# Reordering the three products of a split-format matmul so that two with the same stationary block stand side by side

## Chip, cores and metric

The kernel runs on one core of one Trainium2 chip. The metric is the device time of one execution in microseconds, as the median of several runs; beside it stands one execution taken by the hardware profiler. Engines are named as in the profile: PE (TensorE matmuls), PEld (TensorE loads of the stationary block), DVE (VectorE), ACT (ScalarE), POOL (GpSimd), SP (SyncE, which issues most transfers).

## What is computed

One inference step of a two-layer hybrid decoder trunk for 256 prompt tokens and 8 sample tokens (264 columns in all). Each layer has a Mamba-2 SSD mixer and an RG-LRU mixer behind a common input projection, an output projection, and a channel mixer: a dense SwiGLU in layer 0, eight experts with top-2 routing in layer 1.

```
hn = rmsnorm(x, ln_mix[l]);  proj = hn @ w_in[l]
x  = x + concatenate([y_ssd, y_lru]) @ w_out[l]          # out projection
hn = rmsnorm(x, ln_ffn[l])
l == 0:  x = x + (silu(hn @ w_gate) * (hn @ w_up)) @ w_down          # FFN, 2816 wide
l == 1:  for e in range(8):                                          # experts, 3584 wide
             x = x + gate[:, e] * ((silu(hn @ wg[e]) * (hn @ wu[e])) @ wd[e])
```

All data are float32.

## The kernel before

**Split format.** The input projections multiply plain float32. The out projections, the FFN and the experts use a reduced float32 type (fp32r) instead: each operand is split into a high part (a rounded copy) and a low part (what is left of it), and a product is the sum of three matmuls, high times high, low times high and high times low, gathered in one PSUM bank. ACT writes the high part of a weight tile (`w_hi`, `fw_hi`, line 1425 is its helper), DVE the low part (`w_lo`, `fw_lo`, line 1812 is its helper). `mm(out, lhsT, rhs)` at line 893 records every matmul: `lhsT` is the stationary block (128 by 128, loaded into the array), `rhs` is what streams past it.

**Dense part** (`split_product`, line 921). A unit of weights is 1 MB, 8 blocks of 128 rows by 256 columns (for the FFN's down projection 11 blocks by 128 columns). Here the weight block is stationary and the 264 columns of activations stream. There are 16 products of 8 blocks per half and layer in the out projection, 44 in the FFN's gate and up, and 16 of 11 blocks in its down projection: 784 products of three matmuls. A call first runs over its blocks with weight-high and weight-low in turn against the high activations (`x_hi`), then once more over the blocks with weight-high against the low activations (`x_lo`). For the first output tile of each group the calls pass `hi_ready` and `lo_ready`, which wait block by block until the activation parts are written; all others pass neither.

**Experts** (`product`, line 1289). Activations are gathered in slots: 128 rows per expert, of which the 128-column blocks `xg_hi`, `xg_lo` (gate and up) and `at_hi`, `at_lo` (down) are stationary, while 512 columns of weights stream. `gate_or_up` makes 8 products per unit pair, over half `h` and block `k`. `down` makes 8 as well, by row block `k` and output half `h`, `h` being the inner loop, so that `h` = 0 and `h` = 1 use the same activation block one after the other (`by_half`, in the last step of the last expert, turns these two loops round). A job is one expert: 7 steps of gate, transposes of the step before, up, down of the step before, and one `scatter` of two matmuls in four of the steps. The stream is 42 units of 1 MB per job, through a ring of 6 slots (`wring`) filled by SP and 3 slots of split parts. All of it is run by hardware loops, PE's over 7 jobs, and a last job written out.

What sets the order on PE is the text alone: the engine goes through its own program, with semaphore waits for filled weight parts (`lo_ready`, `flo_ready`), emptied banks (`evac`) and activation parts. The last matmul of a product group signals that its slot or bank is done (`split_used`, `full`, `half_used`, `down_done`).

```
for i, (x, w) in enumerate(((a_hi, w_hi), (a_lo, w_hi), (a_hi, w_lo))):   # line 1291
    ins = mm(out, x, w[slot][:, cols], start=start and i == 0, stop=stop and i == 2)
```

Of the kernel before, what the change touches and what calls it, by code (L numbers as in the profile page):

```python
# [34 lines left out]
T = TP + NB  # L35
# [221 lines left out]
def trunk(nc, a, o):  # L257

    with ExitStack() as ctx:
# [3 lines left out]
        def sem(name):  # L263
            return ctx.enter_context(nc.semaphore(name))
# [215 lines left out]
        w_hi, w_lo = ([split_places[f"w_{part}{i}"] for i in range(SPLITS)] for part in ("hi", "lo"))  # L480
# [77 lines left out]
        hi_ready = sem("hi_ready")  # L558
        lo_ready = sem("lo_ready")
# [25 lines left out]
        def fill(*name):  # L585
            return PLAN.where[name]
# [290 lines left out]
        def _(pe):  # L877
            def begin(*name):

                b, n = fill(*name)  # L880
                if n:
                    pe.wait_ge(evac[b], n)
                return bank[b]
# [8 lines left out]
            def mm(out, lhsT, rhs, start=True, stop=True):  # L892
                return nc.tensor.matmul(out, lhsT, rhs, start=start, stop=stop)  # L893

            def flip(out, in_):
                k = in_.shape[0]
                return nc.tensor.transpose(out, in_, ident[0:k, 0:k])  # L897
# [23 lines left out]
            def split_product(out, j, k0, k_tiles, x_hi, x_lo, col0, hi_ready=None, lo_ready=None):  # L921


                _, _, row0, kn, _, _, cols = UNITS[SPLIT[j]]
                pe.wait_ge(flo_ready, j + 1)
                hi, lo = (p[:, 0:kn * cols].rearrange("p (k n) -> p k n", k=kn)[:, :, col0:col0 + P]
                          for p in fw[j % FSLOTS])
                for kk in range(kn):
                    if hi_ready:
                        hi_ready(k0 + kk)  # L930
                    mm(out[:, 0:T], hi[:, kk], x_hi[:, row0 + kk], start=k0 + kk == 0, stop=False)
                    mm(out[:, 0:T], lo[:, kk], x_hi[:, row0 + kk], start=False, stop=False)
                for kk in range(kn):
                    if lo_ready:
                        lo_ready(k0 + kk)
                    ins = mm(out[:, 0:T], hi[:, kk], x_lo[:, row0 + kk], start=False, stop=k0 + kk == k_tiles - 1)
                return ins

# [119 lines left out]
            def add_square(m):  # L1058

                pe.wait_ge(sq_ready, m + 1)  # L1060
                return mm(squared[:, 0:T], mean_d[:, :], sq[:, m], start=m == 0, stop=m == KD - 1)

            for m in range(KD):
                out = begin("x", m)
                for t in range(3):
                    n = P if t < 2 else NB
                    ins = flip(out[:, t * P:t * P + n], x_in[0:n, t, m * P:(m + 1) * P])
# [4 lines left out]
            for m in range(KD - SQUARES_BEHIND, KD):  # L1072
                ins = add_square(m)
            done(ins, "ln_mix", 0)
            pe.wait_ge(consts_ready, 8)
            for l in range(LAYERS):
# [7 lines left out]
                for m in range(XBC):  # L1084
                    project(("xbc", l, m), l, m, "xbc", lambda k: hn[:, k], KD, normed(m == 0, 16 * l))
                    if m == DT_AT:
                        out = begin("dt", l)
                        pe.wait_ge(wdt_landed, 16 * (l + 1))
                        for k in range(KD):
                            ins = mm(out[0:HEADS, 0:T], w_dt[:, k, :], hn[:, k], start=k == 0, stop=k == KD - 1)  # L1090
# [5 lines left out]
                for m in range(XT):  # L1096
                    project(("xl", l, m), l, m, "xl", lambda k: hn[:, k], KD)
                    if m == 1:
                        pe.wait_ge(xc_ready, 13 * l + 13)
                        for c in range(NC):  # L1100
                            for h in range(2):
                                out = begin("xtok", l, c, h)
                                for i in range(4):
                                    ins = flip(out[:, i * P:(i + 1) * P], xc[:, 4 * h + i, c * Q:(c + 1) * Q])
# [3 lines left out]
                    if m == 3:  # L1108
                        out = begin("btok", l)
                        for c in range(NC):  # L1110
                            for g in range(GROUPS):
                                i = 2 * c + g
                                ins = flip(out[:, i * P:(i + 1) * P], xc[:, XT + g, c * Q:(c + 1) * Q])
                        done(ins, "btok", l)
                    if m == 4:
                        out = begin("cb", l)
                        for c in range(NC):
                            for g in range(GROUPS):
                                i = 2 * c + g
                                ins = mm(out[:, i * P:(i + 1) * P], xc[:, XT + g, c * Q:(c + 1) * Q],  # L1120
                                         xc[:, XT + 2 + g, c * Q:(c + 1) * Q])
                        done(ins, "cb", l)
                    if m == 5:
# [4 lines left out]
                        for c in range(NC):  # L1128
                            for g in range(GROUPS):
                                out = begin("state", l, c, g)  # L1130
# [8 lines left out]
                for m in range(XT):  # L1139
                    project(("gate", l, m), l, m, "gate", lambda k: hn[:, k], KD)  # L1140
                    out = begin("cum", l, m)
                    pe.wait_ge(cum_ready, l + 1)
                    for i in range(2):
                        h = 2 * m + i
                        for part in range(2):
                            ins = mm(out[:, i * TP:(i + 1) * TP], head_id[:, h:h + 1].to_broadcast([HEADS, P]),
                                     cum_parts[:, part, :], start=part == 0, stop=part == 1)
                    done(ins, "cum", l, m)
                    if m == 0:
                        for i in range(2):  # L1150
                            out = begin("final", l, i)
                            evacuated("state", l, 1, i)
                            for q in range(4):
                                ins = flip(out[:, q * P:(q + 1) * P], htf[:, (4 * i + q) * P:(4 * i + q + 1) * P])
                            done(ins, "final", l, i)
                        for g in range(GROUPS):
                            out = begin("inter", l, g)
# [4 lines left out]
                    for mt in gates_at(m):  # L1162
                        evacuated("xl", l, mt)
                        for i, kind in enumerate(("ga", "gx")):
                            out = begin(kind, l, mt)
# [8 lines left out]
                for m in range(XT):  # L1174
# [3 lines left out]
                    if m == LRU_AT:  # L1178

                        pe.wait_ge(h_ready, l + 1)  # L1180
                        for i in range(2):
                            out = begin("hrows", l, i)
                            for q in range(4):
                                ins = flip(out[0:9, q * P:(q + 1) * P], th[:, 4 * i + q, TP - 1:T])
                            done(ins, "hrows", l, i)
                        out = begin("ysam", l)
                        pe.wait_ge(sum_ready, STATE_CHUNKS * (l + 1))
                        heads = ident[:, :].rearrange("p (b m i) -> p i m b", b=NB, i=2)
                        for i in range(2):
                            ins = mm(out[i * HD:(i + 1) * HD, 0:XT * NB], sam_y[:, :], heads[:, i])  # L1190
# [7 lines left out]
                for q, (pair, lru) in enumerate(OUT_ORDER):  # L1198
                    if q == 1:
                        ssd_norm(1)  # L1200
                    for m in (2 * pair, 2 * pair + 1):
                        if l == 1 and m == KD - 1 and not lru:
                            for k in (4, 5):
                                logits(k)
                                token_rows(k)
                        out = begin("out", l, m) if lru else bank[fill("out", l, m)[0]]
                        first = m == 0
                        ins = split_product(
                            out, OUT[l][q], XT * (1 - lru), 2 * XT, mix_hi, mix_lo, m % 2 * P,
                            (lambda k: pe.wait_ge(mix_hi_ready, 16 * l + k + 1)) if first else None,  # L1210
                            (lambda k: pe.wait_ge(mix_lo_ready, 16 * l + k + 1)) if first else None)
                        if not lru:
                            done(ins, "out", l, m)
                    if lru:
                        ins.then_inc(half_used, 1)
                    if l == 1 and OUT_ORDER[q] == (1, 0):
                        for k in (0, 1):
                            logits(k)
                    if l == 1 and OUT_ORDER[q] == (3, 1):
                        for k in (2, 3):  # L1220
                            logits(k)
                        for k in range(4):
                            token_rows(k)
# [6 lines left out]
                if l == 0:  # L1230
                    for m in range(0, FT, 2):
                        for q, kind in enumerate(("fg", "fu")):
                            for i in range(2):
                                first = m + i == 0 and q == 0
                                ready = (lambda k: pe.wait_ge(hn_lo_ready, k + 1)) if first else None
                                hi = (lambda k: pe.wait_ge(hn_hi_ready, k + 1)) if first else None
                                done(split_product(begin(kind, m + i), FFN[m + q], 0, KD, hn_hi, hn_lo, i * P, hi, ready),
                                     kind, m + i)
                                if first:
                                    ln_ffn()  # L1240
                    for m in range(KD):
                        out = begin("fd", m)
                        for half in range(2):
                            ins = split_product(out, FFN[FT + 2 * m + half], FT // 2 * half, FT, hid_hi, hid_lo, 0,
                                                (lambda k: pe.wait_ge(hid_hi_ready, k + 1)) if m == 0 else None,
                                                (lambda k: pe.wait_ge(hid_lo_ready, k + 1)) if m == 0 else None)
                            if half == 0:
                                ins.then_inc(half_used, 1)
                        done(ins, "fd", m)
# [11 lines left out]
            out = begin("rank")  # L1261
            pe.wait_ge(picks_ready, 1)
            for t in range(3):
                terms = [(ones, i) for i in range(t)] + ([(before, t)] if t < 2 else [])
                for n, (w, i) in enumerate(terms):
                    ins = mm(out[:, t * NE:(t + 1) * NE], w[:, :], picked[:, i, :],
                             start=n == 0, stop=n == len(terms) - 1)
# [20 lines left out]

            def product(out, a_hi, a_lo, slot, cols, start, stop):

                for i, (x, w) in enumerate(((a_hi, w_hi), (a_lo, w_hi), (a_hi, w_lo))):
                    ins = mm(out, x, w[slot][:, cols], start=start and i == 0, stop=stop and i == 2)
                return ins

# [1098 lines left out]
```

## Time and profile before

| what | value |
|---|---|
| median of 3 runs | 1751.48 us (1751.04 to 1752.41) |
| the profiled execution's own time | 1749.19 us |
| its span in the trace | 1747.4 us |
| PE busy | 1695.6 us, 97% of the span, 8992 matmuls |
| PEld busy | 1431.5 us, 82%, 8992 loads |
| DVE busy | 1341.6 us, 77% |
| ACT busy | 1075.5 us, 62% |
| granted TensorE clock, mean | 0.996 |
| FFN | about 257 to 460 us |
| experts | about 713 to 1735 us |

A matmul's busy time in this profile overlaps that of its neighbours, since the next one starts before the modelled end of the one before. How fast PE works is therefore read from start to start: from the timeline, or from pieces of the chain of waits, which give a length and a number of matmuls.

### The profile page before, as it was taken

What the parts mean: (1) busy time and instruction counts of PE and PEld (TensorE: products, weight loads), DVE (VectorE), ACT (ScalarE), POOL (GpSimd) and SP (SyncE); (2) the same over time, 40 slices, a digit from 0 to 9 for tenths busy, and PEclk for the clock granted to TensorE, in tenths of its full rate; (3) what the DMA queues carried; (4) which work ended last, traced back from release to release, by engine and by line L of the source; (5) the groups of instructions that cost most, each with busy time, mean ns of one, the idle gap of its engine ahead of it and who ended that gap; (6) DMA issues with size and microseconds to landing.
All of it is one profiled execution on the core that took longest, in us unless ns stands there. A gap on an engine that the chain in (4) does not pass through costs nothing.

```text
span 1747.4 us, 24094 instructions
## 1 busy us (share of the span) xinstructions
PE 1695.6 (97%) x8992; PEld 1431.5 (82%) x8992; DVE 1341.6 (77%) x1307; ACT 1075.5 (62%) x1087; POOL 112.2 (6%) x117
## 2 busy tenths in 40 slices
PE   7999999999999999899999999999999999999996
PEld 5877899999787789788788788788788788787885
DVE  3678666664357766788888888888988888888886
ACT  2538544443243854767776776776766767776775
POOL 2054000000105400000000000000000000000000
PEclk9999999999999999999999999999999999999999
DMA  8455355546545535599899899899999999998992
GB/s 255 145 191 185 122 169 159 180 141 178 179 143 173 201 126 170 209 366 353 324 359 353 326 359 352 326 356 340 339 358 321 354 362 324 351 361 306 373 361 106
DMA packets 257159, 465.51 MB, mean 266 GB/s; under 512 B 8492, under 2 KB 108196, under 8 KB 257056
## 3 DMA queue, kind: packets, MB, share of 16 engines
q1 hardware_dynamic: 250736, 443.28, 73.3%
q0 software_dynamic: 6064, 20.19, 3.4%
q8 instruction: 46, 0.75, 0.2%
q10 hardware_dynamic: 288, 1.08, 0.2%
q14 instruction: 25, 0.20, 0.0%
HBM read 453.70 MB, written 11.15 MB: 266 GB/s over the span
## 4 chain that ended last, share of the span: by engine, by line
PE 85%; DVE 7%; ACT 5%; issue 2%; POOL 0%; DVEq 0%; ACTq 0%; POOLq 0%
PE bank L893 83%; PE bank L897 2%; ACT arena L1425 2%; DVE arena L1809 2%; DVE w_lo L1812 1%; ACT w_hi L1425 1%; ACT bank L1425 1%; DVE moe_rows L1809 1%; DVE fw_lo L1812 1%; ACT fw_hi L1425 1%; DVE cs_t L1812 0%; DVE arena L1812 0%; DVE ysb_lo L1809 0%; ACT rs L1425 0%; DVE rs L1859 0%
## 5 line engine op out<-in xcount | busy, mean ns | idle before, releaser
L1812 DVE TENSOR_TENSOR w_lo<-wring,w_hi 128x2048 fp32r<-128x2048 f32 x336 | 768.3, 2290 | 108.9 <-ACT w_hi L1425 108.2
L1425 ACT ACTIVATE w_hi<-wring 128x2048 fp32r<-128x2048 f32 x336 | 643.8, 1918 | 250.2 <-PE bank L893 250.2
L893 PE MATMUL bank<-w_hi,xg_hi 128*128 128x512 f32 x896 | 357.4, 399 | 13.6 <-DVE w_lo L1812 12.1
L893 PE MATMUL bank<-w_hi,xg_lo 128*128 128x512 f32 x896 | 352.7, 394 | 0.0
L893 PE MATMUL bank<-w_lo,xg_hi 128*128 128x512 f32 x896 | 352.7, 394 | 0.0
L893 PE MATMUL bank<-hn,wring 128*128 128x264 f32 x1152 | 267.4, 390 | 8.5 <-DVE hn L1809 6.4
L893 PEld LDWEIGHTS bank<-hn,wring 128*128 128x128 f32 x1152 | 217.5, 191 | 49.6 <-issue 9.4
L893 PEld LDWEIGHTS bank<-w_hi,xg_hi 128*128 128x128 f32 x896 | 168.4, 188 | 54.1 <-DVE w_lo L1812 13.7
L893 PEld LDWEIGHTS bank<-w_lo,xg_hi 128*128 128x128 f32 x896 | 168.3, 188 | 38.0
L893 PEld LDWEIGHTS bank<-w_hi,xg_lo 128*128 128x128 f32 x896 | 168.6, 188 | 36.3
L893 PE MATMUL bank<-w_hi,at_hi 128*128 128x512 f32 x448 | 177.6, 396 | 1.8 <-DVE at_lo L1812 1.8
L1812 DVE TENSOR_TENSOR fw_lo<-wring,fw_hi 128x2048 fp32r<-128x2048 f32 (+1 forms) x54 | 113.1, 2095 | 84.1 <-ACT fw_hi L1425 84.1
L893 PE MATMUL bank<-w_lo,at_hi 128*128 128x512 f32 x448 | 176.2, 393 | 0.0
L893 PE MATMUL bank<-w_hi,at_lo 128*128 128x512 f32 x448 | 175.2, 391 | 0.0
L1425 ACT ACTIVATE fw_hi<-wring 128x2048 fp32r<-128x2048 f32 (+1 forms) x54 | 94.8, 1756 | 124.6 <-PE bank L893 124.6
L1425 ACT ACTIVATE arena<-bank 128x11 f32<-128x11 f32 (+4 forms) x96 | 31.8, 347 | 146.5 <-PE bank L893 146.4
L1809 DVE SCALAR_TENSOR_TENSOR arena<-bank,par,arena 128x255 f32<-128x255 f32 (+2 forms) x120 | 57.6, 480 | 63.5 <-ACT arena L1425 60.5
L893 PEld LDWEIGHTS bank<-w_hi,at_hi 128*128 128x128 f32 x448 | 84.1, 188 | 20.6 <-DVE at_lo L1812 2.0
L893 PEld LDWEIGHTS bank<-w_lo,at_hi 128*128 128x128 f32 x448 | 84.1, 188 | 20.0
L893 PEld LDWEIGHTS bank<-w_hi,at_lo 128*128 128x128 f32 x448 | 84.4, 188 | 19.4
L893 PE MATMUL bank<-hn_hi,fw_hi 128*128 128x264 f32 x352 | 87.9, 286 | 2.1 <-DVE xT L1812 2.1
L893 PE MATMUL bank<-hn_hi,fw_lo 128*128 128x264 f32 x352 | 87.8, 285 | 0.0
(265 smaller groups left out, 2041.7 us busy)
## 6 DMA issues: line engine op xcount, KB each, us to landing
wring<-in_moe_w_gate SPq DMA_DIRECT2D x112, 1024.0 KB, 5.3
wring<-in_moe_w_up SPq DMA_DIRECT2D x112, 1024.0 KB, 5.3
wring<-in_moe_w_down SPq DMA_DIRECT2D x112, 1024.0 KB, 5.2
wring<-in_w_in SPq DMA_DIRECT2D x36, 1024.0 KB, 5.4
wring<-in_w_out SPq DMA_DIRECT2D x16, 1024.0 KB, 5.2
wring<-in_ffn_w_gate SPq DMA_DIRECT2D x11, 1024.0 KB, 5.5
wring<-in_ffn_w_up SPq DMA_DIRECT2D x11, 1024.0 KB, 5.5
wring<-in_ffn_w_down SPq DMA_DIRECT2D x16, 704.0 KB, 4.7
```

The source lines that it names most:

```text
L893: return nc.tensor.matmul(out, lhsT, rhs, start=start, stop=stop)
L897: return nc.tensor.transpose(out, in_, ident[0:k, 0:k])
L1425: return nc.scalar.activation(out, in_, fn, **kw)
L1809: return V.scalar_tensor_tensor(out=out, in0=in0, scalar=scalar, in1=in1, op0=op0, op1=op1)
L1812: return V.tensor_tensor(out, in0, in1, op)
```

## The change

Both edits change only the order in which the three matmuls of a product are issued. In the experts low activation times high weights now comes first, then high times high and high times low, which share their stationary block. In `split_product` every call without `hi_ready` and `lo_ready` now goes over its blocks once: low weight times high activation, high times high, high weight times low activation; here the last two share the stationary weight block. Calls with the two waits keep their order. No matmul, wait, transfer, tile or instruction on another engine is added or taken away; the sums gather in another order.

```diff
@@ split_product
+                if not lo_ready:
+                    for kk in range(kn):
+                        k = row0 + kk
+                        mm(out[:, 0:T], lo[:, kk], x_hi[:, k], start=k0 + kk == 0, stop=False)
+                        mm(out[:, 0:T], hi[:, kk], x_hi[:, k], start=False, stop=False)
+                        ins = mm(out[:, 0:T], hi[:, kk], x_lo[:, k], start=False, stop=k0 + kk == k_tiles - 1)
+                    return ins
                 for kk in range(kn):
-                    if hi_ready:
-                        hi_ready(k0 + kk)
+                    hi_ready(k0 + kk)
                     mm(out[:, 0:T], hi[:, kk], x_hi[:, row0 + kk], start=k0 + kk == 0, stop=False)
                     mm(out[:, 0:T], lo[:, kk], x_hi[:, row0 + kk], start=False, stop=False)
                 for kk in range(kn):
-                    if lo_ready:
-                        lo_ready(k0 + kk)
+                    lo_ready(k0 + kk)
                     ins = mm(out[:, 0:T], hi[:, kk], x_lo[:, row0 + kk], start=False, stop=k0 + kk == k_tiles - 1)
                 return ins
@@ product
-                for i, (x, w) in enumerate(((a_hi, w_hi), (a_lo, w_hi), (a_hi, w_lo))):
+                for i, (x, w) in enumerate(((a_lo, w_hi), (a_hi, w_hi), (a_hi, w_lo))):
```

In the rows below a name reads output<-streamed,stationary. PE, the first down products of a step in the experts' loop, before; banks 4 and 5 take the two output halves:

```order
L893 MATMUL bank4<-w_hi2,at_hi 128x512
L893 MATMUL bank4<-w_hi2,at_lo 128x512
L893 MATMUL bank4<-w_lo2,at_hi 128x512
L893 MATMUL bank5<-w_hi2,at_hi 128x512
L893 MATMUL bank5<-w_hi2,at_lo 128x512
L893 MATMUL bank5<-w_lo2,at_hi 128x512
```

The third and the fourth row already use one and the same stationary block of `at_hi`. The same place now:

```order
L893 MATMUL bank4<-w_hi2,at_lo 128x512
L893 MATMUL bank4<-w_hi2,at_hi 128x512
L893 MATMUL bank4<-w_lo2,at_hi 128x512
L893 MATMUL bank5<-w_hi2,at_lo 128x512
L893 MATMUL bank5<-w_hi2,at_hi 128x512
L893 MATMUL bank5<-w_lo2,at_hi 128x512
```

The shared block has moved into each product (rows two and three, five and six), and the pair across the two banks is gone.

PE, the out projection's second output tile in layer 0, before, the first five rows and the last of its product (the names here are output<-streamed activation,stationary weight):

```order
L893 MATMUL bank<-mix_hi,fw_hi 128x264
L893 MATMUL bank<-mix_hi,fw_lo 128x264
L893 MATMUL bank<-mix_hi,fw_hi 128x264
L893 MATMUL bank<-mix_hi,fw_lo 128x264
...
L893 MATMUL bank<-mix_lo,fw_hi 128x264 x8
```

And now:

```order
L893 MATMUL bank<-mix_hi,fw_lo 128x264
L893 MATMUL bank<-mix_hi,fw_hi 128x264
L893 MATMUL bank<-mix_lo,fw_hi 128x264
L893 MATMUL bank<-mix_hi,fw_lo 128x264
L893 MATMUL bank<-mix_hi,fw_hi 128x264
L893 MATMUL bank<-mix_lo,fw_hi 128x264
```

The eight matmuls against `mix_lo` have moved from the end of the call to a place behind each high-high matmul.

## Rows read from the trace of the kernel before

**Rows 1.** The page: busy time, granted clock by slices, chain by engine.

```profile
PE 1695.6 (97%) x8992; PEld 1431.5 (82%) x8992; DVE 1341.6 (77%) x1307; ACT 1075.5 (62%) x1087; POOL 112.2 (6%) x117
...
PEclk9999999999999999999999999999999999999999
...
PE 85%; DVE 7%; ACT 5%; issue 2%; POOL 0%; DVEq 0%; ACTq 0%; POOLq 0%
```

**Rows 2.** Busy time by stretch: window, busy us by engine, PEclk, DMA share, GB/s.

```profile
257.00:391.00 134.00, 133.76 (x1071) 133.25 (x1072) 83.86 (x112) 57.86 (x70) 0.00 (x0) 0.99 0.51 156
391.00:456.00 65.00, 65.00 (x534) 64.97 (x533) 29.30 (x28) 23.53 (x24) 0.00 (x0) 1.00 0.69 205
713.00:1733.00 1020.00, 1006.13 (x4608) 822.48 (x4609) 889.98 (x599) 730.91 (x494) 0.00 (x0) 1.00 0.94 338
```

**Rows 3.** Groups of instructions: count, busy us, mean ns, idle before and releaser.

```profile
L1812 DVE TENSOR_TENSOR w_lo<-wring,w_hi 128x2048 fp32r<-128x2048 f32 x336 | 768.3, 2290 | 108.9 <-ACT w_hi L1425 108.2
L1425 ACT ACTIVATE w_hi<-wring 128x2048 fp32r<-128x2048 f32 x336 | 643.8, 1918 | 250.2 <-PE bank L893 250.2
L893 PE MATMUL bank<-w_hi,xg_hi 128*128 128x512 f32 x896 | 357.4, 399 | 13.6 <-DVE w_lo L1812 12.1
...
L893 PEld LDWEIGHTS bank<-w_hi,at_hi 128*128 128x128 f32 x448 | 84.1, 188 | 20.6 <-DVE at_lo L1812 2.0
L893 PEld LDWEIGHTS bank<-w_lo,at_hi 128*128 128x128 f32 x448 | 84.1, 188 | 20.0
```

**Rows 4.** Pieces of the chain that ended last: start us, length us, matmuls.

```profile
257.24 202.20 PE bank L893 x1616
...
732.94 17.14 PE bank L893 x74
```

**Rows 5.** What PE waited for from 740 us on: total us, times, longest.

```profile
PE bank L893 <- DVE w_lo L1812: 9.6, 7, 1.4
```

**Rows 6.** What SP's DMA queue waited for: total us, times, longest.

```profile
SPq L706 <- DVE w_lo L1812: 833.7, 330, 18.0
```

**Rows 7.** Timeline of PE, an up projection, eleven gaps long: start us, us.

```profile
1185.95 0.39 PE L893 MATMUL bank<-w_hi,xg_lo 128*128 128x512 f32 x1
...
1188.50 0.40 PE L893 MATMUL bank<-w_hi,xg_hi 128*128 128x512 f32 x1
```

**Rows 8.** Timeline of PE, the down projection behind it, in part.

```profile
1191.54 0.39 PE L893 MATMUL bank<-w_hi,at_lo 128*128 128x512 f32 x1
1191.77 0.39 PE L893 MATMUL bank<-w_lo,at_hi 128*128 128x512 f32 x1
1192.00 0.39 PE L893 MATMUL bank<-w_hi,at_hi 128*128 128x512 f32 x1
...
1192.69 0.40 PE L893 MATMUL bank<-w_hi,at_hi 128*128 128x512 f32 x1
1192.93 0.40 PE L893 MATMUL bank<-w_hi,at_lo 128*128 128x512 f32 x1
...
1194.09 0.40 PE L893 MATMUL bank<-w_hi,at_hi 128*128 128x512 f32 x1
```

**Rows 9.** Timeline of PEld, the loads in the same place.

```profile
1191.77 0.19 PEld L893 LDWEIGHTS bank<-w_hi,at_hi 128*128 128x128 f32 x1
1192.00 0.19 PEld L893 LDWEIGHTS bank<-w_hi,at_lo 128*128 128x128 f32 x1
```

**Rows 10.** Timeline of PE, a scatter and the gate projection behind it.

```profile
1179.28 0.40 PE L893 MATMUL bank<-ysb_hi,sct 128*128 128x512 f32 x1
1179.51 0.39 PE L893 MATMUL bank<-ysb_lo,sct 128*128 128x512 f32 x1
1179.73 0.39 PE L893 MATMUL bank<-w_hi,xg_hi 128*128 128x512 f32 x1
```

**Rows 11.** Timeline of PE, second half of a gate projection.

```profile
1183.69 0.39 PE L893 MATMUL bank<-w_lo,xg_hi 128*128 128x512 f32 x1
...
1184.83 0.39 PE L893 MATMUL bank<-w_hi,xg_lo 128*128 128x512 f32 x1
```

## Prediction, made before the result was known

> **What bounds the kernel now.** I read the page's busy shares first [rows 1]: PE is busy 97% of the span, its clock stands at the full level (2.4 GHz) in all forty slices, and the chain that ended last runs over PE for 85%. So time is to be had or lost only where PE's own stream gets shorter or longer. The stretches [rows 2] say the same for the two parts that the change touches: in the FFN PE is busy 133.8 of 134 us and 65.0 of 65; in the experts 1006 of 1020, with DVE at 890, ACT at 731 and transfers at 338 GB/s. Then I looked for anything else close to the bound. PE waits only 9.6 us for low weight parts in the whole expert stage [rows 5], while ACT sits 250 us waiting for PE to free a slot [rows 3], and SP holds its transfers for 834 us until DVE has read a slot [rows 6]. Both sides wait for PE, none for long the other way.
>
> A matmul's busy time (394 to 399 ns) overlaps its neighbours', so I take the gap from start to start. The experts' clean pieces hold 74 matmuls in 17.14 us, the FFN's one piece 1616 in 202.20 us [rows 4]: 17.14 / 74 = 231.6 ns for 512 columns, 202.20 / 1616 = 125.1 ns for 264. The difference of 106.5 ns over 248 columns is 0.4294 ns a column; 264 of them are 113.4 ns, and 125.1 - 113.4 = 11.7 ns stay for each matmul whatever its width. These 11.7 ns are all that could depend on the stationary block. Every load lasts 188 ns [rows 3], but it starts with the matmul before (at 1191.77 both) [rows 8, 9] and lies beside it.
>
> **What the change does, by number.** Experts: 8 jobs x 7 steps x 24 = 1344 products, each with one pair that shares its stationary block now. The kernel before had pairs too, between the two output halves of `down`: 4 in each of 56 steps less the 4 of the last step, 220. Dense: 784 products, less those that keep their order (2 layers x 16 in the out projection, 8 in the first gate tile, 22 in the first down tile, 62 in all), 722. Net new pairs: 1344 - 220 + 722 = 1846. Nothing is removed: the built program has as many weight loads as matmuls, and as many of each as before. Everything rests on what a load costs when it brings the block that is in the array already, and on what reordering does to the gaps of all 4032 + 2166 reordered matmuls.
>
> **The price of a pair.** The trace of before shows such pairs, because `down` had them. The first sight: a pair's second load is there and lasts as long as any (188 ns, in `w_hi,at_hi` and `w_lo,at_hi` alike, 448 of each) [rows 3]; in the timeline the load of `at_hi` at 1191.77 brings the block that the matmul just started also uses, and takes 0.19 us like the next [rows 9]. The second sight is better, as it counts time. An up projection has no pair; the down projection behind it has two in its first twelve gaps (1191.77 to 1192.00 is one). Eleven gaps take 1188.50 - 1185.95 = 2.55 us in the one [rows 7] and 1194.09 - 1191.54 = 2.55 us in the other [rows 8]. Two pairs made no difference that 10 ns would show, so at most 5 ns a pair. I take 0. The bounds are the nearest rows on either side. Below: a pair that costs none of the fixed part saves 11.7 ns, 1846 x 11.7 = 21.6 us. Above: the second matmul of a scatter shares its block with the first and starts 0.23 us after it, the next, with a new block, 0.22 us after that [rows 10]; ten ns more for the shared block, 1846 x 10 = 18.5 us. Neither reading is alone enough, since single gaps lie between 0.22 and 0.24 us anywhere [rows 8, 10].
>
> The Trainium skill, TensorE: Matmul & The Clock Gate, "Back-to-back issue gap", puts a warm gap of N columns at N / 2.4 + 2.5 ns, so 215.8 ns for 512 and 112.5 ns for 264. By that rule the gaps read here are 15.8 and 12.6 ns too long, and if the load's turn were to blame and a pair escaped it, the sum would be 1124 x 15.8 + 722 x 12.6 = 26.9 us less, an estimate, 1722 us in profile time. The rows speak against it: the pairs that stood in `down` did not escape.
>
> **The rest of the change costs nothing, and here is its cover.** In the dense calls the low activations (`x_lo`) are needed at once and no longer after 16 matmuls (16 x 125 ns = 2.0 us). Only calls without waits changed, and each stands behind a call of its group that waited for all blocks, so nothing is late; if that cover were gone, each of the few groups would stall by 2 us at most. Low weights come first in the dense calls, but the wait ahead of the call is for high and low together. In the experts `a_lo` comes first, and both bank and activation parts have been waited for before the group. The signals that free a slot or bank hang on the last matmul as before, so DVE, ACT and SP get them after the same count of matmuls. Were PE to gain 22 us in all, DVE would be busy 890 of about 1000 us and late rather seldom. The queue of no other engine is passed.
>
> **The sum.** Loads removed 0; pairs 1846 x 0 = 0; waits 0. Profiled execution: 1749.2 - 0 = 1749.2 us, its own time. The median of the runs shown is 2.3 us above it, so the forecast is 1751.5 us. A measurement of this kernel can tell about 0.2% (3.5 us) from no change, which is 0.56 ns on each reordered matmul: a fine threshold, and why the chance of "same" is not higher.
>
> **Rivals.**
>
> *The pair starts sooner.* For it: 11.7 ns of each gap are not streaming, and the block is there already. Against it: rows 7 and 8. At half the fixed part it gives 1846 x 5.9 = 10.9 us, 1740.6; at all of it 1729.9. Chance 0.11.
>
> *The pair collides (the slower side).* While a matmul streams, the load for the next one reads the same block that the array was just filled from, and the second matmul starts later. Its place is the second matmul of each pair in the experts and the dense part. For it: the scatter's 0.23 against 0.22 us [rows 10]. Against it: rows 7 and 8. At half of the bound, 5 ns, it gives 1846 x 5 = 9.2 us, 1760.7. It decides from 3.5 / 1846 = 1.9 ns a pair. Chance 0.12.
>
> *The gaps shift as a whole.* The gap is not the same everywhere: in the second half of a gate projection five gaps take 1.14 us, 228 ns each [rows 11], in the down projection eleven take 2.55, 231.8 each [rows 8], with one of 0.24 us in between. Whether a stretch runs at the one or at the other pace may depend on which block is loaded beside which stream, and the change deals these anew. For it: kinds of matmul that are alike in form have these different gaps. Against it: rows 7 and 8 agree although blocks, banks and slots differ, which speaks for a place in the program, and places do not move. If the experts all went at the fast pace: 4032 x 3.6 = 14.5 us, 1737.0; at a third of that 1746.7. If they lost what they could gain in that third, 1756.3. Chance 0.23, of which 0.14 on the fast side, for there the rows show more room.
>
> That the change doesn't do what it says is the forecast itself: pairs side by side, and no load saved.
>
> **The numbers.** Forecast 0.54; pair sooner 0.11; pair collides 0.12; shift 0.14 faster and 0.09 slower. Faster by over 0.2%: 0.11 + 0.14 = 0.25. Within: 0.54. Slower: 0.12 + 0.09 = 0.21. For the range I take in the pair at half its gain (1740.6) and the collision at 5 ns (1760.7), widened by the spread of the runs: 1740 to 1761. Left out are a pair free of all fixed cost, the experts wholly at the fast pace, and a collision near 10 ns, together under 0.2.
>
> **What would show it.** Right: 8992 loads, each 188 ns; pieces of 74 matmuls at 17.14 us within 0.04; the FFN's long piece at 202.2 us within 0.8; ACT's wait for PE near 250 us. Wrong towards faster: fewer loads than matmuls, or gaps in the pair under 0.225 us, pieces of 74 near 17.0 or below. Wrong towards slower: gaps in the pair at 0.235 us or more with the others unchanged (collision), or all gaps moved (shift). If the pieces hold their length and the time moves all the same, the cause lies in a wait, first of all PE's for `w_lo`, and the argument from the stream was wrong.

## The result, and the profile after

The changed kernel takes 1747.49 us (median of 12 runs, 1743.39 to 1750.40), the kernel before in the same comparison 1750.43 us (12 runs). The ratio is 0.9981, 95% interval 0.9972 to 0.9989: faster by 0.19%, small, but clear of no change. The forecast was no change.

The page of the changed kernel, the lines that answer to [rows 1, 3]:

```profile
PE 1689.3 (97%) x8992; PEld 1426.6 (82%) x8992; DVE 1341.7 (77%) x1307; ACT 1075.4 (62%) x1087; POOL 112.4 (6%) x117
...
L1817 DVE TENSOR_TENSOR w_lo<-wring,w_hi 128x2048 fp32r<-128x2048 f32 x336 | 768.4, 2291 | 108.9 <-ACT w_hi L1430 108.2
L1430 ACT ACTIVATE w_hi<-wring 128x2048 fp32r<-128x2048 f32 x336 | 643.8, 1918 | 250.3 <-PE bank L893 250.2
L893 PE MATMUL bank<-w_hi,xg_lo 128*128 128x512 f32 x896 | 357.3, 399 | 13.7 <-DVE w_lo L1817 12.1
...
L893 PEld LDWEIGHTS bank<-w_lo,at_hi 128*128 128x128 f32 x448 | 84.1, 188 | 20.1
L893 PEld LDWEIGHTS bank<-w_hi,at_hi 128*128 128x128 f32 x448 | 84.4, 188 | 19.4
```

Nothing was removed: 8992 loads for 8992 matmuls, 188 ns each, the second of a pair (the last row but one, whose block the high-high matmul ahead of it has used) like any other. ACT's wait for PE is 250.2 us as before, to the tenth.

The chain of waits of the changed kernel (start us, length us, matmuls), and the one piece of before that the rows ahead of the prediction did not show:

```profile
254.35 200.93 PE bank L893 x1616
458.29 39.70 PE bank L893 x176
...
726.93 17.14 PE bank L893 x74
```

```profile
462.45 41.39 PE bank L893 x176
```

A piece of the experts has kept its 17.14 us [rows 4]. The FFN's piece is 200.93 us where it was 202.20. And a piece that the change does not touch, the first 176 matmuls of layer 1, is 39.70 us where it was 41.39.

The down projection of an expert step, in the timeline of the changed kernel, against [rows 8]:

```profile
1185.49 0.39 PE L893 MATMUL bank<-w_hi,at_hi 128*128 128x512 f32 x1
1185.72 0.39 PE L893 MATMUL bank<-w_lo,at_hi 128*128 128x512 f32 x1
1185.96 0.39 PE L893 MATMUL bank<-w_hi,at_lo 128*128 128x512 f32 x1
...
1188.04 0.40 PE L893 MATMUL bank<-w_hi,at_lo 128*128 128x512 f32 x1
```

From 1185.49 to 1188.04 there are eleven gaps and 2.55 us, as in both projections of before. Added up from start to start, the 4032 matmuls of the experts take 952.32 us before and 952.45 us after.

**Where the 5.8 us between the two spans (1747.4 and 1741.6) are**, by the starts of each stage's first matmul: 2.5 ahead of PE's first projection and 0.1 in the mixer of layer 0, all of it ahead of the first changed instruction; 0.2 in the first out projection; 1.1 in gate and up; 0.1 in the FFN's down projection; 1.6 in layer 1's mixer, which is unchanged; 0.3 in the second out projection; 0.1 lost in the experts and 0.1 behind them. Counted call by call, 1.85 us stand where the change is, all in the dense calls. The rest had to be told apart from chance.

### The profile page after: what moved, and what is told of

It reads as the page before. It is cut to its first block, busy times and chain, and to the rows that moved or that the text cites. A ratio compares the mean times of both kernels' runs of the same rounds, so it can differ in the third digit from the quotient of the medians.

```text
span 1741.6 us, 24094 instructions
## 1 busy us (share of the span) xinstructions
PE 1689.3 (97%) x8992; PEld 1426.6 (82%) x8992; DVE 1341.7 (77%) x1307; ACT 1075.4 (62%) x1087; POOL 112.4 (6%) x117
## 4 chain that ended last, share of the span: by engine, by line
PE 85%; DVE 7%; ACT 5%; issue 2%; POOL 0%; DVEq 0%; ACTq 0%; POOLq 0%
PE bank L893 83%; PE bank L897 2%; ACT arena L1430 2%; DVE arena L1814 2%; DVE w_lo L1817 1%; ACT w_hi L1430 1%; ACT bank L1430 1%; DVE moe_rows L1814 1%; DVE fw_lo L1817 1%; ACT fw_hi L1430 1%; DVE cs_t L1817 0%; DVE arena L1817 0%; DVE ysb_lo L1814 0%; ACT rs L1430 0%; DVE rs L1864 0%
## 5 line engine op out<-in xcount | busy, mean ns | idle before, releaser
L1430 ACT ACTIVATE w_hi<-wring 128x2048 fp32r<-128x2048 f32 x336 | 643.8, 1918 | 250.3 <-PE bank L893 250.2
L893 PE MATMUL bank<-w_hi,xg_lo 128*128 128x512 f32 x896 | 357.3, 399 | 13.7 <-DVE w_lo L1817 12.1
L893 PE MATMUL bank<-w_hi,xg_hi 128*128 128x512 f32 x896 | 352.8, 394 | 0.0
L893 PE MATMUL bank<-hn_hi,fw_hi 128*128 128x264 f32 x352 | 100.1, 285 | 2.1 <-DVE xT L1817 2.1
L893 PE MATMUL bank<-hn_hi,fw_lo 128*128 128x264 f32 x352 | 100.4, 286 | 0.0
```

Of the source, the lines that this page charges most:

```text
L1430: return nc.scalar.activation(out, in_, fn, **kw)
```

## The experiments

**Which edit.** `control` is the kernel before; `experts_only` has one of the two edits, `dense_only` the other, `dense_no_pair` has the dense edit without the pair.

```diff
 dense_no_pair, against dense_only
-    mm(lo[:, kk], x_hi[:, k]);  mm(hi[:, kk], x_hi[:, k]);  mm(hi[:, kk], x_lo[:, k])
+    mm(hi[:, kk], x_hi[:, k]);  mm(lo[:, kk], x_hi[:, k]);  mm(hi[:, kk], x_lo[:, k])
```

> The kernel before once more, unchanged. It shows how far two sets of runs of one and the same kernel lie apart, and whether the gaps from matmul to matmul repeat. Every theory expects a ratio within 0.1% of 1, 123.3 ns a gap in the FFN's gate and up and 952.3 us for the 4032 matmuls of the experts. If the stretch ahead of the first out projection and the one between FFN and second out projection differ from those of the profile of before by 1 to 3 us, then so much of the 5.8 us between the two spans (before and changed) is no work of the change.

> Only product is changed, the dense part keeps its order. Theory A: no difference, the experts' matmuls take 952.3 to 952.5 us from start to start, the same gaps at the same places. Theory B: 2 to 3 us faster (ratio 0.9985). Theory C: ratio 1 within its interval.

> Only split_product is changed, the experts keep their order. Theory A (the gain sits in the dense part: shorter gaps there, 1.1 ns each in gate and up, 1.9 us in all): about 1.9 us faster than before (ratio 0.9989), FFN gate and up 132.8 to 132.9 us, experts as before. Theory B (the gain comes from the experts' pairs and the dense part is noise): no difference. Theory C (the gain is chance in the granted clock): no difference that repeats in the gaps.

> As dense_only, but each block's three matmuls go high-high, low-high, high-low, so that the low activations are taken in the same loop and no two neighbours share their stationary block. Theory A1 (the shared block shortens the gaps): gate and up back at 123.3 ns a gap, 134.0 us, time as before. Theory A2 (what shortens them is the order of the streams, since the second loop over the low activations, at 124 to 127 ns a gap, is gone): about 122.1 ns, 132.8 us, as in dense_only.

Measured ratios to before: `control` 0.9998 (0.9988 to 1.0007), `experts_only` 1.0007 (0.9994 to 1.0020), `dense_only` 0.9978 (0.9966 to 0.9989), `dense_no_pair` 0.9991 (0.9981 to 1.0001). The times say that the gain is in the dense edit; to tell its two forms apart they are too coarse, and the gaps are not. Thirty gate and up calls (24 matmuls each), from the first matmul of the sixth call to that of the thirty-sixth, take 87.80 us in before, `control` and `experts_only`, and 87.00 us in the changed kernel, `dense_only` and `dense_no_pair`, within each set the same to 2 ns: 2927 and 2900 ns a call. No pair is needed for the gain. The sixth and the thirty-sixth call of before begin with the first and the last of these rows of its timeline:

```profile
277.08 0.28 PE L893 MATMUL bank<-hn_hi,fw_hi 128*128 128x264 f32 x1
...
364.88 0.28 PE L893 MATMUL bank<-hn_hi,fw_hi 128*128 128x264 f32 x1
```

and of the changed kernel with these:

```profile
274.10 0.28 PE L893 MATMUL bank<-hn_hi,fw_lo 128*128 128x264 f32 x1
...
361.10 0.28 PE L893 MATMUL bank<-hn_hi,fw_lo 128*128 128x264 f32 x1
```

The experts' 4032 gaps are 952.3 to 952.5 us in all four. That the gain sits in the dense order (A) and not in the shared block (A2 against A1) holds; the experts' pairs (B) are refuted.

**Does a stationary block that stays cost less?** Two kernels overdo it; both compute another sum than the kernel should. The first does the same in the down projection, with block 0 of `at_hi`.

```diff
 experts_one_block                                       dense_one_block
-  product(.., xg_hi[:, h, c], xg_lo[:, h, c], ..)     -  mm(out, lo[:, kk], ..)   mm(out, hi[:, kk], ..)
+  product(.., xg_hi[:, h, 0:P], xg_hi[:, h, 0:P], ..) +  mm(out, hi[:, 0], ..)    mm(out, hi[:, 0], ..)
```

> The changed kernel, but in the experts every gate, up and down matmul of a row half or step uses one stationary block (the first of the high activations), so the expert outputs are another sum: 12 or more matmuls in a row share their block instead of two. One look. If a shared block shortened a gap at all, even by 2 ns, the 4032 gaps of the experts would fall from 952.4 us by 7 us or more. The theory that the stationary block does not matter expects 952.3 to 952.6 us, and the same gaps at the same places (a step of a down projection: 232 231 232 228 230 233 241 ns and so on).

> The changed kernel, but every matmul of a reordered dense call takes block 0 of the high weights, so these sums are others (and the routing behind them, which may make the experts take more passes; only the dense part is read). One look. If neither the sharing nor the place of the stationary block matters, a gate or up call keeps its 24 gaps of the changed kernel (2900 ns in all, 119 120 120 124 121 122 ...). If loads of a new block cost something, the sum falls, at most to 24 x 112 = 2690 ns.

The FFN's piece in the chain of waits of `dense_one_block` (with no drop of the clock, see below; `dense_no_pair` has 199.38) and two neighbouring loads of `experts_one_block`, both of the same block:

```profile
259.64 199.39 PE bank L893 x1616
```

```profile
1175.85 0.19 PEld L893 LDWEIGHTS bank<-w_hi,at_hi 128*128 128x128 f32 x1
1176.08 0.19 PEld L893 LDWEIGHTS bank<-w_lo,at_hi 128*128 128x128 f32 x1
```

With twelve and more matmuls in a row on one block the experts take 952.35 us, the changed kernel 952.45, and in nearly all down projections the gaps stand at the same places (a down projection begins 232 230 232 228 230 233 241 ns, against 231 231 232 228 230 233 241). Thirty dense calls take 87.00 us with one block a call, as with sixteen. So it has no part in the gap which block is loaded, whether it is new, shared or the same throughout. The Trainium skill, TensorE: Matmul & The Clock Gate, "Step-by-step: what each phase is for", says that the load of the next block runs during the matmul before, over a read port of its own. The trace agrees on the first: a load begins with the matmul before it and its 188 ns fit the 231.6 ns of 512 columns. On the port no run here shows anything. In the dense calls loads of 188 ns follow each other every 121 ns, so they overlap one another. Every kernel here has one load for each matmul, so what the load as such adds to the gap is not shown.

**What in the dense order counts?** These kernels change only what streams, or when. `second_loop_hi` and the two one-stream kernels compute another sum; `dense_pair_first` and `dense_hi_lo_hi` keep the experts' old order.

```diff
 dense_pair_first:  streams of a block  low, high, high       (the changed kernel: high, high, low)
 dense_hi_lo_hi:                        high, low, high
 three_loops:       low weight x high; then high x high; then high weight x low, each over all blocks
 loop_even_odd:     before, but the second loop visits blocks 0 2 4 6 1 3 5 7
 second_loop_hi:    before, but the second loop streams x_hi
-                       mm(.., x_hi[:, k]) ..  mm(.., x_lo[:, k])
+ dense_one_stream:     mm(.., x_hi[:, row0])  in all three
+ one_stream_odd:       mm(.., x_hi[:, row0 + 1])  in all three
```

> As dense_only, but each block's matmuls go high weight x low activation, high x high, low weight x high activation: the pair comes first, and the streams alternate low, high, high. One look. If only it matters that the second loop over the low activations is gone, calls take 2900 ns as in dense_only and dense_no_pair; if the pair or its place mattered, they would differ from both by more than 10 ns.

> As dense_only, but the streams of a block go high, low, high activation (low weight, high weight, high weight; the pair is kept). One look. dense_only, dense_no_pair and dense_pair_first all take 2900 ns a call with streams high, high, low in a cycle. If the gap depends on the step from stream to stream, this order differs from 2900 ns by more than 10 ns although its pairs and weights are those of dense_only; if what counts is only that the low activations are in the same loop, it is 2900 too.

> The changed kernel, but its dense calls run three loops: low weight x high activation over all blocks, high x high over all, high weight x low activation over all. One look. If a run of neighbouring tiles, each streamed once, is what makes a gap long (124.9 ns in the second loop of before), a call takes about 24 x 124.9 = 2998 ns; if one loop or several is all that counts it takes 2927 ns; if the multiset of streams counts alone, 2900.

> The kernel before, but the second loop of split_product, over the low activations, visits blocks 0, 2, 4, 6 and then 1, 3, 5, 7, where no calls wait. One look. Before, a gate or up call's first 16 gaps take 1929 ns (120.6 each), its last 8 take 999 ns (124.9 each). If these 8 are long because each stream begins 1056 bytes behind the one before, another step changes them by 2 ns each or more, and leaves the first 14 alone. If they are long because of their place in the call, nothing changes. If it is the second loop as such, they stay near 125.

> The kernel before, but in calls without waits the second loop streams the high activations again instead of the low ones, so these sums are others. One look. If the low activations' place in memory makes the second loop long, a call falls from 2927 ns to 2900 or less; if the loop's order does, it stays at 2927.

> The changed kernel, but every matmul of a reordered dense call streams the same tile of high activations, so these sums are others (the routing too). One look. The tiles are 264 columns of 4 bytes, 1056 bytes apart, so each begins at another offset. If the gap depends on where the stream begins or on the step from one stream to the next, the pattern of 24 gaps changes and its sum of 2900 ns falls or rises by more than 24 ns. If the place in the program alone sets the gaps, the pattern stays as it is.

> As dense_one_stream, but the one tile streamed is the second of its half (it begins 1056 bytes further on, at an odd multiple of 32 bytes), so these sums are others. One look. If the gap depends on the offset at which a stream begins, this tile has the shorter gaps that make up the mean: 2 x 2900 - 2960 = 2840 ns a call. If it depends only on whether the stream changes, it is 2960 as in dense_one_stream.

Measured, the thirty gate and up calls and, beside them, fourteen calls of the FFN's down projection (33 matmuls each):

| kernel | 30 gate/up calls, us | 14 down calls, us |
|---|---|---|
| before, control, experts_only | 87.80 | 56.42 |
| second_loop_hi | 87.80 | 56.23 |
| loop_even_odd | 87.70 | 56.50 |
| changed, dense_only, dense_no_pair, both one_block | 87.00 | 56.29 |
| dense_pair_first | 87.00 | 56.14 |
| dense_hi_lo_hi | 87.00 | 55.99 |
| three_loops | 87.00 | 55.95 |
| dense_one_stream | 88.80 | 56.79 |
| one_stream_odd | 87.60 | 56.33 |

The FFN's piece in the chain of waits of `dense_one_stream`, which has a drop of the clock as before has:

```profile
258.09 204.10 PE bank L893 x1616
```

What these show: the streams set the gap. With one tile throughout the gaps become even (122 to 125 ns) and the call longer; a tile 1056 bytes further on gives 40 ns a call less, so the offset of a stream counts. What they refute: that the low activations' place made the gate and up calls long (`second_loop_hi` keeps 87.80, though its down calls are 0.19 us shorter, so there the place has a part); that runs of neighbouring tiles are slow (`three_loops` is all such runs, expected near 2998 ns a call, and has 2900); that one loop instead of several is what helps (three loops do as well as one). The even tile's 88.80 and the odd tile's 87.60 do not have 87.00 as their mean, as offsets alone would want. In `loop_even_odd` the last eight gaps of a call fell from 999 to 978 ns as that theory wanted, but the first sixteen rose from 1929 to 1946, and the call came out 3 ns shorter: a call has a length that goes with its whole order, and the single gaps share it out. Why the order of before has 27 ns more than five others stays open. The kernel of all these with the shortest dense calls is `three_loops`, 0.35 us below the changed kernel in the down calls; its one run (1746.70 us, before it 1748.66) can't rank it, and it was not timed further.

**The rest of the gain: the granted clock.** The 176 matmuls of layer 1 have two lengths, 41.39 and 39.70 us, and nothing between but one of 41.14. The stretch of 15 us around them in before, and the same in the profile of the changed kernel (busy us by engine, PEclk, DMA share, GB/s):

```profile
456.00:471.00 15.00, 11.97 (x47) 9.59 (x46) 6.90 (x13) 2.82 (x5) 4.84 (x7) 0.89 0.37 110
```

```profile
456.00:471.00 15.00, 12.71 (x56) 8.99 (x57) 7.83 (x15) 2.97 (x6) 1.18 (x3) 1.00 0.50 159
```

In the one PE's clock falls from 2.4 to 1.2 GHz for a while behind the 3.03 us for which PE waits for `hn`, in the other, with the same wait, it does not. The like happens at PE's pause ahead of the FFN, whose piece of 1616 matmuls is 200.9 us with a drop and 199.4 without. All five profiles of the old dense order have both drops. The ten of a new order (without the two one-stream kernels and the delayed ones) have 11 of 20. That is 0.9 drops fewer at 1.5 to 1.7 us, some 1.4 us. Two kernels, timed beside the changed one, ask whether the change brings that about.

```diff
 ffn_delay (11 times), ffn_delay_long (24 times); after_again and after_third are the changed kernel
                 if not lo_ready:
+                    for _ in range(11 if j == FFN[12] and col0 == 0 else 0):
+                        mm(out[:, 0:T], hi[:, 0], x_hi[:, row0], start=True, stop=True)
                     for kk in range(kn):
```

> The changed kernel once more, as a mark for the next run on the same chip. If the gain is 1.85 us of shorter gaps (counted from start to start) plus about 1.3 us from fewer drops of the granted clock, it is 2.5 to 4 us faster than before (ratio 0.9977 to 0.9986), and the mean granted clock over its runs is about 0.001 above that of the kernel before. If only the gaps count, the ratio is 0.9989 and the clocks agree.

> The changed kernel with 11 extra matmuls (264 columns, their result is overwritten) in one gate call in the middle of the FFN: 11 x 0.121 = 1.33 us more, so that PE's pause ahead of layer 1 comes as long after its pause ahead of the FFN as in the kernel before. Theory D (whether the clock drops at the second pause depends on when that pause comes after the first one): the clock drops come back, the mean clock falls to that of the kernel before, and the time is 1.33 + about 1.3 us above after_again, level with before or 0.5 us under it less the gaps' gain. Theory E (the clocks' difference is chance): 1.33 us above after_again, and the clocks of the two agree.

> The changed kernel as a mark for the next two on the same chip: 2.5 to 3.5 us faster than before (all runs of the new dense order so far against all of the old: 3.0 us).

> ffn_delay once more (11 extra matmuls, 1.33 us). Theory D (when PE's second pause comes after the first decides how often the clock drops there): 2.6 us above after_third. Theory E (clock by chance): 1.3 us above.

> As ffn_delay, but 24 extra matmuls, 24 x 0.121 = 2.9 us, which puts the second pause 1.6 us later than in the kernel before. Theory D: the drops become rarer again, so it is about 2.9 us above after_third, hardly more than ffn_delay_again although it does 1.6 us more. Theory E: 2.9 us above after_third and 1.6 us above ffn_delay_again. A profile of it with no drop at the second pause speaks for D, one with a drop for E.

Measured: `after_again` 0.9984 (0.9970 to 0.9998), `after_third` 0.9978 (0.9969 to 0.9988), `ffn_delay` 1.0001 (0.9988 to 1.0013) and 0.9993 (0.9984 to 1.0002), `ffn_delay_long` 1.0006 (0.9994 to 1.0017). By mean span the short delay is 2.6 and 2.2 us above the changed kernel beside it, where the extra matmuls are 1.33 us; but these differences have 95% intervals of 2.5 and 1.7 us either way, so each alone is no more than the extra matmuls can explain. Its mean clock over 24 runs is 0.9941, that of the changed kernel beside it 0.9944 and 0.9951, and its two profiles have both drops. The long delay, which theory D wanted back among the rare drops, is 4.8 us above (1.7 either way) for 2.9 us of matmuls, its clock is 0.9936, and its profile has both drops, in the chain of waits:

```profile
257.75 203.82 PE bank L893 x1640
464.58 41.14 PE bank L893 x176
```

Theory D in that form is refuted, and chance (E) expected less for the long delay than came.

The traces hold more than these times: the moments at which the granted clock falls. The first fall, in the changed kernel and in `ffn_delay` (window, busy us by engine, PEclk, DMA share, GB/s), and what follows at the second pause of `ffn_delay`, its fall and the length of its 176 matmuls:

```profile
254.56:255.56 1.00, 1.00 (x10) 1.00 (x10) 0.77 (x4) 0.62 (x2) 0.00 (x0) 1.00 0.73 241
255.57:256.57 1.00, 1.00 (x7) 1.00 (x6) 0.60 (x2) 1.00 (x4) 0.00 (x0) 0.50 0.05 17
```

```profile
254.56:255.56 1.00, 1.00 (x10) 1.00 (x10) 0.78 (x4) 0.64 (x2) 0.00 (x0) 1.00 0.55 178
255.57:256.57 1.00, 1.00 (x7) 1.00 (x6) 0.58 (x2) 1.00 (x4) 0.00 (x0) 0.50 0.00 0
459.36:460.36 1.00, 0.78 (x4) 0.70 (x5) 1.00 (x4) 0.00 (x0) 0.00 (x0) 1.00 0.82 303
460.37:461.37 1.00, 1.00 (x4) 0.79 (x3) 1.00 (x3) 0.00 (x0) 0.00 (x0) 0.50 1.02 401
```

```profile
459.58 41.39 PE bank L893 x176
```

Both runs are alike up to the first fall; in the one the layer 1 piece begins 202.73 us behind it and has no drop, in the other 204.01 us behind it and has one. Sixteen of the twenty profiles have the first fall, and the time from it to the layer 1 piece sorts them all. It is 203.45 to 205.30 us in the eleven with a second drop (before 204.15, `ffn_delay_long` 205.30), 202.54 to 203.21 us in four of the five without, and 205.86 us in the fifth, `dense_one_stream`. So the moment of the second pause, counted from the first fall and not from the first pause, goes with the drop. The new order shortens the way to it by 1.3 us, which puts four of its six such profiles short of the band; the long delay was not long enough to leave it on the far side. This sorting was found in the traces afterwards, and no run was made to test it. What ties the drop to that moment stays open.

Two more places have falls that these counts leave out, and they differ from run to run of one kernel: behind the first 20 us, and from about 702 us on, ahead of the experts. `after_again` is the changed kernel and its profile is 1751.6 us long, that shown above 1741.6: 6.1 us more ahead of the first out projection, 1.2 in layer 1's mixer and 4.2 between the second out projection and the experts, where its clock is at 1.2 GHz for a while, less 1.5 in the FFN. By the mean clock of the profiles (0.9952 for the five of the old order, 0.9948 for the ten of the new) the new order has no fewer falls in all.

The timed runs are many more. Over all of them, by mean span, the new order is 3.2 us below the old (57 and 110 runs, 95% interval 2.4 to 4.0), and its mean clock is higher, 0.9952 against 0.9941. A straight line through the 167 runs, of span against clock, gives 1.4 us for each 0.001 of clock, and at equal clock the new order 1.7 us below the old (1.2 to 2.1), which agrees with the 1.85 us of gaps. The rest, about 1.5 us, goes with the clock. That the change causes it is likely at the second pause and not shown for the whole.

## Why the prediction was wrong

- *What bounds the kernel.* Right: PE alone, and every other engine's wait kept its length.
- *"Loads removed 0", "the price of a pair" taken as 0.* Right, and shown well beyond the two pairs on which it stood: 952.32 us of expert gaps with 220 pairs, 952.45 with one in every product, 952.35 with one block throughout. The rival in which the pair starts sooner would have shown in `experts_one_block`, the collision too; neither is there. The scatter's 0.23 against 0.22 us [rows 10] is no price of a shared block, then; it fits a place among gaps that all differ.
- *The fixed part of 11.7 ns.* Mis-sized. The FFN's piece [rows 4] holds a drop of the clock of 1.5 us and other matmuls beside the products. Call by call a gap is 122.0 ns, not 125.1, and the same sum then leaves some 5 ns; the forecast did not hang on it, but the 21.6 us and 10.9 us of the rival in which the pair starts sooner are twice what these 5 ns allow.
- *"Rows 7 and 8 agree, places do not move."* This is the step that failed. It was read in the experts, where its sum holds, with another order and with one block throughout. (In some stretches of 24 expert matmuls the gaps are dealt otherwise from one profile to the next, by up to 12 ns a gap and some 50 ns a stretch, in the unchanged `control` as well; the sum over all stays.) I carried it over to the dense calls, whose gaps I had not lined up by place. There the streams are tiles 1056 bytes apart and what the change reorders is what streams, not only what is loaded. That took 27 ns off a gate or up call, 0.58 us in the two out projections, 1.14 us in gate and up, 0.13 in the down projection, 1.85 us, where the sum has 0.
- *The rival in which the gaps shift as a whole* named the effect, gaps dealt anew, but laid it to the block that is loaded beside a stream, which had no part, and priced it in the wrong part: the experts, with 4.8 to 14.5 us, which gave 0.1 us the other way.
- *The clock.* Put at nothing, without a reason. The page's row has one digit for each fortieth of the span, and 9 stands for anything from 90% up, so it hid two drops [rows 1]; that all forty slices stood at the full level was a misreading. The stretch of the FFN shows 0.99 [rows 2], and I passed over it. About 1.5 of the 3.2 us go with the clock.
- *The time and the range.* 1747.5 us lies within 1740 to 1761; the middle, 1751.5, is 4 us above it, 1 us of which is the median of before that moved with more runs. The change of 0.19% is just under the 0.2% that the prediction took for the least to be told; the interval tells it from nothing all the same. That the range held is no credit to the mechanism, since its width came from the two rivals of the pair.

## What to carry to other kernels

Putting two matmuls with the same stationary block side by side gained nothing here, where every matmul carries its own load and the load lies beside the matmul ahead: look whether the loads' count falls, before anything else. Where a reordering is to be priced at nothing, line up the gaps from start to start place by place in each part of the program that it touches, since one part says nothing about the other. And look at the granted clock in stretches of some 15 us behind each pause of PE: a drop cost 1.5 to 1.7 us here, about as much as the edit's shorter gaps brought, and an edit that shifts a later pause by a microsecond may bring one in or keep one out.

## What the runs showed of the hardware that I had not expected

Gaps between matmuls of one form differ by up to 18 ns (224 to 241 ns at 512 columns, 115 to 133 at 264), and in the gate and up calls of most kernels these patterns repeat from call to call and from run to run to 1 to 3 ns. At 512 columns their sum stayed whatever block was stationary; at 264 they changed with the order and the offset of what streams: 30 calls take 87.00, 87.60, 87.70, 87.80 or 88.80 us. And whether the clock fell at a pause of 3.03 us went with how long after the first fall the work behind the pause began: 203.45 to 205.30 us with a drop, 203.21 us and less or 205.86 us without.
